# Neighbourhood attention scores: full 128-row products with zero-padded queries in place of two 64-row halves

### Which function is being tuned?

```python
def neighbourhood_latent(q, k, v, kc, vc, rpb):
    ...
    scale = d ** -0.5
    ...
        s_loc = jnp.einsum('bqhd,bkhd->bhqk', qr, kr).astype(jnp.float32) * scale + bias.astype(jnp.float32)
        s_loc = jnp.where(mask, s_loc, -jnp.inf)
        s_ctx = jnp.einsum('bqhd,blhd->bhql', qr, kc).astype(jnp.float32) * scale
        p = jax.nn.softmax(jnp.concatenate([s_loc, s_ctx], axis=-1), axis=-1)
    ...
        return jnp.einsum('bhqk,bkhd->bqhd', p_loc, vr) + jnp.einsum('bhql,blhd->bqhd', p_ctx, vc)

def c_mixer(u, uc, in_w, out_w, rpb, need_ctx):
    ...
    q, k, v, z = proj(u)
    q_c, k_c, v_c, z_c = proj(uc)
    o = neighbourhood_latent(q, k, v, k_c, v_c, rpb)
    y = (o * jax.nn.silu(z)) @ out_w
```

### What was edited?

The queries of a head keep 64 partitions, the half that their place in the pair of heads gives, and the other half of the 128 is set to zero by GpSimd at the start of the product stage. The keys of two heads lie one above the other in 128 partitions, all 768 of them in one row, copied out of PSUM in two pieces (512 and 256) for both heads together. The scores of a unit are one product of 128 rows and 512 columns and one of 128 rows and 256 columns, and they start at the first column of a PSUM bank, where they started 128 columns in before. `tok_T` is a helper that other mixers use already: it makes a product of 512 latent tokens and one of 256 context tokens, and copies each out.

```diff
-                m, x = sm[:, 0, n:n + 1], self.s_at(n, P, P + SEQ)
-                dve_step.then(dve, dve.tensor_reduce(m, self.s_at(n, P + SEQ, P + SEQ + CTX), AXX, ALU.max))
+                m, x = sm[:, 0, n:n + 1], self.s_at(n, 0, SEQ)
+                dve_step.then(dve, dve.tensor_reduce(m, self.s_at(n, SEQ, SEQ + CTX), AXX, ALU.max))
...
             def pool(self, pool):
+                for x in self.zeroed:
+                    pool.memset(x, 0.0).then_inc(sem("halves_zeroed"), 1)
+                pool.wait_ge(sem("halves_zeroed"), self.zeroed_at + len(self.zeroed))
                 self.neighbours.band(pool, range(4))
...
-                QT, KT = region(6144, 2, 4, SEQ), region(10240, 8, NTA // 2 * P)
+                QT, KT = region(6144, 2, 4, SEQ), region(10240, 4, NTA * P)
...
+                p.zeroed = [QT[(1 - hh) * DH:(2 - hh) * DH, hh] for hh in range(2)]
+                p.zeroed_at = 2 * g
                 for n in range(4):
                     def take(dve, ps, n=n, QT=QT):
                         for hh in range(2):
-                            for half in (slice(0, DH), slice(DH, P)):
-                                i = dve.tensor_scalar(QT[half, hh, n, :], ps[0][hh * DH:(hh + 1) * DH, :], DH ** -0.5, None, ALU.mult)
+                            r = slice(hh * DH, (hh + 1) * DH)
+                            i = dve.tensor_scalar(QT[r, hh, n, :], ps[0][r, :], DH ** -0.5, None, ALU.mult)
                         return i
...
                 for n in range(4):
-                    def latent_keys(act, ps, n=n, KT=KT):
-                        for hh in range(2):
-                            r = slice(hh * DH, (hh + 1) * DH)
-                            act.activation(KT[0:DH, 2 * n + hh, :], ps[0][r, 0:3 * P], ACT.Copy)
-                            i = act.activation(KT[DH:P, 2 * n + hh, 0:P], ps[0][r, 3 * P:SEQ], ACT.Copy)
-                        return i
-
-                    def context_keys(act, ps, n=n, KT=KT):
-                        for hh in range(2):
-                            i = act.activation(KT[DH:P, 2 * n + hh, P:3 * P], ps[0][hh * DH:(hh + 1) * DH, 0:CTX], ACT.Copy)
-                        return i
-                    p.job("a", mm_T(us[1], 0, KC, 512, (n * P, n * P + P), XT, 0, SEQ), latent_keys, units=(us[1],))
-                    p.job("a", mm_T(us[1], 0, KC, 512, (n * P, n * P + P), XT, SEQ, CTX), context_keys, units=(us[1],),
-                          release=(1,) if n == 3 else ())
+                    tok_T(p, us[1], 0, KC, 512, (n * P, n * P + P), XT, KT[:, n, :], lambda d: copy_out("a", d), "a", True, n == 3)
...
                 def scores(h, i, QT=QT, KT=KT):
                     q = QT[:, h % 2, h // 2, i * P:(i + 1) * P]
-                    return [(P, 4 * P, q[0:DH], KT[0:DH, h, :]), (4 * P, 7 * P, q[DH:P], KT[DH:P, h, :])]
-                a = Neighbours(f"na{g}", 8, NT, lambda i: (P, P + 768), scores,
+                    return [(0, SEQ, q, KT[:, h // 2, 0:SEQ]), (SEQ, SEQ + CTX, q, KT[:, h // 2, SEQ:SEQ + CTX])]
+                a = Neighbours(f"na{g}", 8, NT, lambda i: (0, 768), scores,
```

### What does the profiler show before the change?

One profiled execution on the slowest core, in us unless ns is written; L12 is line 12 of the kernel. 1 busy time (PEld: TensorE's weight loads), 2 busy tenths in 40 slices (PEclk: granted clock), 3 DMA queues, 4 the chain that ended last, 5 costly groups with the idle time before them and its releaser, 6 DMA issues. The chain is left out here.

```text
span 3344.5 us, 30732 instructions
## 1 busy us (share of the span) xinstructions
PE 2847.3 (85%) x12394; PEld 1426.5 (43%) x12394; DVE 839.7 (25%) x2159; ACT 643.0 (19%) x1388; POOL 192.8 (6%) x144
## 2 busy tenths in 40 slices
PE   7999949778867999998588777489999997999997
PEld 3454533222223444444332222146655564555554
DVE  1130421101102202112211110323714443054044
ACT  2220410000001000001000000213503342142143
POOL 1000010000000000000100000110010102012001
PEclk9999959999998999998699999799999998999999
DMA  5502059999984333224699999701001011121100
GB/s 186 232 26 76 26 216 380 427 427 427 428 335 170 125 115 112 101 75 176 244 428 427 427 427 428 277 25 34 1 27 39 13 51 48 51 73 48 51 23 32
DMA packets 117647, 604.84 MB, mean 181 GB/s; under 512 B 9701, under 2 KB 23978, under 8 KB 92794
## 3 DMA queue, kind: packets, MB, share of 16 engines
q1 hardware_dynamic: 91632, 537.15, 39.8%
q10 hardware_dynamic: 20618, 46.89, 4.0%
q0 software_dynamic: 5248, 18.75, 1.5%
HBM read 559.17 MB, written 43.52 MB: 180 GB/s over the span
## 5 line engine op out<-in xcount | busy, mean ns | idle before, releaser
L479 PE MATMUL psum<-ring,XT 128*128 128x512 f32 (+3 forms) x1216 | 480.2, 555 | 14.7 <-ACT arena L1705 6.6
L469 PE MATMUL psum<-XT,ring 128*128 128x512 f32 (+1 forms) x1152 | 444.2, 547 | 2.8 <-DVEq L2078 2.8
L1061 PE MATMUL psum<-arena 128*64 128x512 f32 x1280 | 306.1, 624 | 114.0 <-DMA arena<-in_expert_w_gu 113.8
L479 PEld LDWEIGHTS psum<-ring,XT 128*128 128x128 f32 x1216 | 230.2, 190 | 256.4 <-issue 222.4
L469 PEld LDWEIGHTS psum<-XT,ring 128*128 128x128 f32 x1152 | 219.3, 191 | 226.8 <-issue 215.6
L561 PE MATMUL psum<-ring,arena 128*128 128x512 f32 x704 | 306.1, 593 | 8.5 <-DVEq L2078 4.2
L1061 PE MATMUL psum<-ring,arena 128*64 128x512 f32 x768 | 191.5, 646 | 70.0 <-DMA ring<-in_expert_w_gu 67.2
L686 PE MATMUL psum<-arena 64*128 64x384 f32 (+8 forms) x704 | 221.1, 500 | 27.1 <-ACT arena L740 22.1
L1061 PEld LDWEIGHTS psum<-arena 128*64 128x64 f32 x1280 | 91.5, 142 | 300.2 <-issue 172.9
L1131 DVE TENSOR_TENSOR arena<-arena,psum 64x512 f32<-64x512 f32 x64 | 44.1, 689 | 692.4 <-ACT arena L1134 692.4
L561 PEld LDWEIGHTS psum<-ring,arena 128*128 128x128 f32 x704 | 132.2, 190 | 171.9 <-issue 159.3
(11 more groups left out here) (246 smaller groups left out, 2323.5 us busy)
## 6 DMA issues: line engine op xcount, KB each, us to landing
arena<-in_expert_w_gu SPq DMA_DIRECT2D x80, 2048.0 KB, 24.7
ring<-in_expert_w_gu SPq DMA_DIRECT2D x48, 2048.0 KB, 24.6
arena<-in_expert_w_down SPq DMA_DIRECT2D x40, 2048.0 KB, 28.1
ring<-in_expert_w_down SPq DMA_DIRECT2D x24, 2048.0 KB, 28.1
ring<-in_ada_w SPq DMA_DIRECT2D x12, 2048.0 KB, 9.3
ring<-in_fox_w_in SPq DMA_DIRECT2D x8, 2048.0 KB, 8.4
arena<-xg_dram ACTq DMA_DIRECT2D x32, 512.0 KB, 10.3
y_dram<-arena ACTq DMA_DIRECT2D x128, 128.0 KB, 8.6
```

Source lines behind the costliest of these rows:

```text
L469: i = pe.matmul(ps[0][0:cols_[1] - cols_[0], 0:ntok], w[:, c, cols_[0]:cols_[1]], x[:, c, tok:tok + ntok], start=(c == 0), stop=(c == k - 1))
L479: i = pe.matmul(ps[0][:, 0:width], x[:, c, t * P:(t + 1) * P], w[:, c, c0:c0 + width], start=(c == 0), stop=(c == k - 1))
L1061: i = pe.matmul(psum[side * BR:(side + 1) * BR, 0:FF], x[:, 4 * part + c, :], w[:, c, side * FF:(side + 1) * FF], start=(part == 0 and c = ...
```

### How long did it take before?

| | |
|---|---|
| median of three runs | 3346.29 us (3341.66 to 3348.23) |
| the profiled execution: time, span | 3346.29 us, 3344.5 us |
| TensorE busy | 2847.3 us (85%) |
| VectorE busy | 839.7 us (25%) |
| ScalarE busy | 643.0 us (19%) |
| GpSimd busy | 192.8 us (6%) |

### What was predicted before the run?

The prediction took TensorE to bound both neighbourhood attention stages: 0.79 us more for each of 16 pairs in two stages, 25.3 us, less about 0.5 us a stage of covered waits, gave 3371 us, range 3362 to 3379.

### Did it help?

The edit cost 0.64% of the run time.

The changed kernel takes 3367.62 us (median of five runs, 3365.01 to 3373.77), the kernel before 3346.29 us beside it: a ratio of 1.0064, with a 95% interval from 1.0053 to 1.0076. It is slower by 21.3 us.

The account below looks back on a forecast made before the run.

Parts of the forecast that it names:

- That TensorE sets the pace of the two attention stages: Neighbourhood attention stages: TensorE busy 83.8 of 91 us, above VectorE and ScalarE, so longer score products are paid in full.
- That the side-by-side running is what is lost: Scores of a block: four 384-column passes, two side by side in row halves, become 512 and 256 columns in turn.
- The size, 0.79 us a pair: Pair of blocks: 4.77 us before, 5.56 us in the second mixer's same shape; 16 pairs in two stages, 25.3 us more.
- some 0.2 us: Smoother switch from scores to transposes, some 0.2 us on each of 64 blocks, 13 us less in the opposite case.
- That the removed copies are worth nothing: Product stage: half the query copies and fewer, wider key copies save nothing, as TensorE waits only 0.8 us there.
- The strongest way to the other side: Row halves do not truly overlap, so only smoother switches remain: 13 us less, 3333 us; chance of faster 0.03.
- what the start of a stage gives back: Score products wait 5.5 us in a stage; longer products would cover about 0.5 us of it a stage.
- the forecast of 25.3 us less 1 us: Both attention stages: 25.3 us more from 0.79 us a pair, less about 0.5 us a stage of covered waits.

### Why was the prediction right, and which of its terms was off?

The main cause: before, a unit's scores were two products of 64 rows and 384 columns in opposite row halves of TensorE, which ran side by side; after, they are products of 128 rows, 512 and 256 columns, which run in turn. TensorE sets the pace of both attention stages, so a pair of units went from 4.77 to 5.55 us, the two stages grew by 10.92 and 11.35 us, and the kernel by 21.3 us, from 3346.29 to 3367.62 us (ratio 1.0064, 1.0053 to 1.0076).

- **That TensorE sets the pace of the two attention stages, so that longer scores are paid in full: right.** An undisturbed pair of units took 4.77 us before and 5.55 us after, 0.78 us more. From the fourth to the sixteenth pair, 12 pairs with their waits, the first stage needed 58.63 us before and 68.02 us after: 0.78 us a pair as well.
- **That the side-by-side running is what is lost, and not that zeros are multiplied: right.** With the scores cut back to the 64 rows that hold the queries, all in one half, the pair got longer still, 6.03 us, and the kernel took 3388.54 us. With the 512 columns in one half and the 256 in the other the pair took 5.18 us and the kernel 3357.34 us; these two kernels' attention stages differ only in which half of the rows the second product uses. With the kernel before unchanged but for the transposes put between the halves, a half product without a partner held TensorE for 0.84 us, as long as two side by side (0.85 us), and the kernel took 3374.31 us (one run). The kernel before took 3344.43 us beside these runs. The Trainium skill, TensorEngine Tiling (Array Packing), section Tiling Modes, says that different tiles work in parallel; the traces agree, as those 0.84 and 0.85 us show.
- **The size, 0.79 us a pair, read from the second mixer's attention stage, which ran the same columns (on 96 rows) already: right**, 5.55 us a pair beside the 5.56 us read there. It has two parts, as the kernel with 64 rows in one half shows. Columns in turn instead of side by side cost 0.64 us a unit (scores to transposes 1.48 and 1.49 us instead of 0.85 and 0.84), or 1.28 us a pair, for two units. Work of 128 rows throughout gives 0.48 us a pair back (6.03 to 5.55 us), at the borders between scores and the work around them; that is 0.24 us a unit, where the prediction put some 0.2 us. The Trainium skill, TensorEngine Tiling (Array Packing), section Tiling Modes, also says "Mode switching requires drain", and that changing only the tile isn't such a switch. The 0.48 us agrees with it, though no run separates a drain from the weight loads at those borders.
- **That the removed copies are worth nothing: right.** The first product stage took 140.72 us before and 140.65 us after, with half the query copies and the fewer, wider key copies. The zeros took 3.65 us on GpSimd at its beginning and the stage was no longer for them.
- **The strongest way to the other side (the halves don't overlap, so the same columns cost the same in turn, 3333 us): its premise is refuted** by the two kernels with 64-row products on the new keys, 5.18 us a pair with the columns in opposite halves and 6.03 us in one, and by the half product that took as long alone as two side by side.
- **The term that was mis-sized: what the start of a stage gives back.** The prediction took 0.5 us a stage off, for waits that longer products would cover, and nothing for the clock. The stage starts gave back 1.63 and 1.37 us (up to the fourth pair they grew by 0.74 and 1.00 us, where three pairs at 0.79 us are 2.37 us). More than half of this was the clock. Before, TensorE waited 3.50 us behind the first scores of the first stage, and the granted clock then stood at 0.50 (1.2 GHz) from 2961 to 2967 us; in the second stage, behind 3.49 us, it was 0.58 and 0.56 in the two stretches from 3216 to 3220 us. After, TensorE waited 2.85 us in both stages and the clock stayed at 1.00. With filler products in that wait and nothing else changed, the kernel before kept the clock at 1.00 too, and its stages reached the fourth pair 1.01 and 0.74 us sooner. What is left is 0.62 and 0.63 us a stage, near the 0.5 us that the prediction gave the waits. The rows fit it: with the clock at 1.00 and the old scores TensorE waited 0.90 and 0.38 us for ScalarE in front of the third pair's two units, with the longer scores 0.64 us in front of the first alone. No run changes these waits by themselves.

So the forecast of 25.3 us less 1 us became 22.3 us in the two stages. The spans of the profiled executions differ by 21.4 us, as the changed kernel's came to this mixer 0.8 us earlier. That the medians, too, differ by 21.3 us is in part chance: 13 runs of the kernel before lie up to 13.6 us apart.

### What carries over to other kernels?

Where a product needs only half of TensorE's rows, look whether its neighbour in the program uses the other half: padding to full rows with zeros turns two products that run side by side into two that run in turn, and where TensorE sets the pace the columns of both are paid for (here 0.78 us more for each pair of units). Price it by the distance of starts, scores to the next operation, and from a stage of the same kernel that already runs the new shape; that includes the switch at the border too. Cut the halves evenly: 512 beside 256 columns took 1.05 us to the next operation, 384 beside 384 took 0.85 us.

### What was not expected of the hardware?

Half products of different units pair up as well as those of one: with the transposes moved between a unit's halves, the second half of a unit and the first of the next took 0.85 us to the next transposes, as long as one half product alone (0.84 us).

64-row products in turn are slower than 128-row ones of the same columns between 128-row work: a pair of units 6.03 and 5.55 us.

Behind nearly equal waits the granted clock stayed low for different times. With 64 rows in one half it was 0.50 from 3243 to 3258 us in the second stage, behind a wait of 4.09 us, and only from 2970 to 2976 us in the first, behind 4.10 us. It is one execution, the slowest of four, and why the two stages differ is not shown. With the change as it is the clock stayed at 1.00 behind 2.85 us in both stages.
